# First gate tiles of the mixture among MLA's last steps, and other places for its blocks between mLSTM's and RWKV's products

**Profiler page.** How to read it: one execution, slowest core, us unless ns; L and a number is a source line. 1 busy time by engine, 2 the same in 40 slices (tenths; PEclk the granted TensorE clock), 3 DMA queues, 4 the chain that set the end, 5 groups by cost and what they waited for, 6 DMA issues and landing times.

```text
span 1937.6 us, 27707 instructions
## 1 busy us (share of the span) xinstructions
PE 1828.2 (94%) x11116; PEld 1354.7 (70%) x11116; DVE 575.2 (30%) x1316; ACT 446.2 (23%) x963; POOL 112.6 (6%) x190
## 2 busy tenths in 40 slices
PE   6999799999999899999999997899999998999997
PEld 5576466777766677777766765677777676777775
DVE  1331246341203334330044213453411122533301
ACT  2233223122112331111131332231321222311100
POOL 1002100000001110000010030000100010100000
PEclk9999879999999999999999998699999999999999
DMA  8513303137335534333164133031454364333431
GB/s 295 180 54 79 128 33 111 49 106 293 117 148 195 222 116 144 137 131 134 47 247 152 39 83 120 22 128 50 165 196 152 131 251 170 127 131 130 139 127 47
DMA packets 67058, 257.84 MB, mean 133 GB/s; under 512 B 8561, under 2 KB 36658, under 8 KB 39666
## 3 DMA queue, kind: packets, MB, share of 16 engines
q1 hardware_dynamic: 55154, 201.62, 29.8%
q0 software_dynamic: 11360, 54.21, 7.5%
q10 hardware_dynamic: 416, 0.25, 0.0%
HBM read 246.85 MB, written 9.19 MB: 132 GB/s over the span
## 4 chain that ended last, share of the span: by engine, by line
PE 89%; DVE 4%; issue 3%; ACT 3%; DMA 1%; SPq 0%; DVEq 0%; POOL 0%; ACTq 0%; POOLq 0%
PE banks L784 39%; PE banks L813 17%; PE banks L735 7%; PE banks L768 6%; PE banks L791 5%; PE banks L732 4%; PE banks L842 3%; PE banks L740 3%; PE banks L1030 1%; DVE o_branches L1861 1%; PE banks L1406 1%; PE banks L1001 1%; PE banks L1425 1%; DMA weight_ring<-in_w 1%; DVE x_residual L1861 1%
## 5 line engine op out<-in xcount | busy, mean ns | idle before, releaser
L784 PE MATMUL banks<-h_normed,weight_ring 128*128 128x288 f32 x1888 | 459.4, 407 | 1.1 <-ACT h_normed L1488 1.1
L784 PEld LDWEIGHTS banks<-h_normed,weight_ring 128*128 128x128 f32 x1888 | 359.2, 190 | 99.8 <-ACT h_normed L1488 1.5
L813 PE MATMUL banks<-h_normed,weight_ring 128*128 128x288 f32 x1024 | 288.4, 430 | 7.5 <-ACT values_by_token L1651 7.4
L813 PEld LDWEIGHTS banks<-h_normed,weight_ring 128*128 128x128 f32 x1024 | 198.6, 199 | 68.0 <-ACT values_by_token L1651 10.2
L784 PE MATMUL banks<-work,weight_ring 128*128 128x288 f32 (+1 forms) x960 | 226.8, 399 | 1.8 <-issue 1.8
L784 PEld LDWEIGHTS banks<-work,weight_ring 128*128 128x128 f32 x960 | 182.5, 190 | 45.8 <-issue 2.6
L1488 ACT ACTIVATE work<-banks 128x512 f32<-128x512 f32 (+8 forms) x204 | 93.8, 460 | 286.0 <-PE banks L740 77.3
L768 PE MATMUL banks<-h_normed,weight_ring 128*128 128x288 f32 x480 | 123.8, 410 | 0.0
L1861 DVE TENSOR_TENSOR squares<-squares 128x288 f32<-128x288 f32 (+2 forms) x40 | 20.3, 508 | 329.4 <-ACT squares L1526 329.2
L768 PEld LDWEIGHTS banks<-h_normed,weight_ring 128*128 128x128 f32 x480 | 88.7, 190 | 30.7 <-issue 9.2
L842 PE MATMUL banks<-h_normed,weight_ring 128*128 128x288 f32 x288 | 80.7, 440 | 25.2 <-DMA weight_ring<-in_w 18.7
(11 more groups left out here) (300 smaller groups left out, 1733.2 us busy)
## 6 DMA issues: line engine op xcount, KB each, us to landing
weight_ring<-in_w SPq DMA_DIRECT2D x172, 1024.0 KB, 4.8
work<-in_mem_k POOLq DMA_DIRECT2D x12, 1024.0 KB, 11.1
work<-in_mem_v POOLq DMA_DIRECT2D x12, 1024.0 KB, 9.5
work<-in_pool SPq DMA_DIRECT2D x128, 80.0 KB, 2.0
weight_ring<-in_pool SPq DMA_DIRECT2D x64, 80.0 KB, 2.0
projected<-in_mem_k POOLq DMA_DIRECT2D x4, 1024.0 KB, 22.7
projected<-in_mem_v POOLq DMA_DIRECT2D x4, 1024.0 KB, 6.1
weight_ring<-in_pool POOLq DMA_DIRECT2D x32, 80.0 KB, 2.2
```

The lines of the kernel that those rows point to most:

```text
L784: last = mm(ps[:, bank, 0:width], block_of(first + k), rhs(k), start=k == 0, stop=k == n - 1)
L813: last = mm(ps[:, BANK[g], 0:N], block_of(t[2] + k), H[:, k, :] if t[0] == "gate" else O[:, 2 * n + k, :], start=k == 0, stop=k == t[3] - 1)
```

**Timings so far.**

- median of 3 runs: 1941.77 us (1938.07 to 1952.65)
- profiled execution's own time: 1939.52 us
- its span: 1937.6 us
- TensorE busy: 1828.2 us (94%)
- VectorE, ScalarE, GpSimd busy: 575.2, 446.2, 112.6 us
- mean granted TensorE clock: 0.965
- chain that ended last: PE 89%, DVE 4%, issue 3%, ACT 3%, DMA 1%

**Reference program.**

```python
h = _rms_norm(x, lp['norm_pre_mix'])
proj = h @ lp['w_in']
p_gla, p_mla, p_rwkv, p_mlstm, p_gate = _split_cols(proj, PROJ_SIZES)
...   # o_gla, o_mla, o_rwkv, o_mlstm: (rows, 256) each
branches = jnp.stack([o_gla, o_mla.astype(f32), o_rwkv, o_mlstm], axis=2).astype(dt)
up = jnp.einsum('btnc,ncd->btnd', branches, lp['w_branch'])
gates = jax.nn.sigmoid(p_gate.reshape(bsz, T, N_BRANCH, D_MODEL))
mixed = jnp.sum(gates * up, axis=2) @ lp['w_out']
```

**Change tried.** It puts 11 blocks of the mixture between the steps of MLA's last pair, and so moves the counts up to 74 ahead; from `mix(82)` on they stand as before, but for blocks that now stand inside two loops of RWKV-7's sample part. Gates 0, 1 and 4 are evicted raw and get their sigmoid in place later. Three `up_out` stand ahead of the wait for `ml_num` instead of further back.

```diff
 LOG_EXP, SILU, SIGMOID, GELU = "natural_log_exp_and_others", "silu_and_others", "sigmoid_and_others", "gelu_and_others"
+MADE_LATER = (0, 1, 4, 6, 7)
...
         (1, "halo first_scaled ca_ot"),
-        (2, "gate_made ca_max ca_o ca_oc ca_p ca_pn ca_pt ca_ptc ca_s conv_halo mla_max mla_ol mla_olc mla_p mla_pn mla_pt mla_ptc mla_s"),
+        (5, "gate_made"),
+        (2, "ca_max ca_o ca_oc ca_p ca_pn ca_pt ca_ptc ca_s conv_halo mla_max mla_ol mla_olc mla_p mla_pn mla_pt mla_ptc mla_s"),
         (3, "rw_bg rw_bgc rw_pair rw_pairm"),
...
        turn(ps[0:NS, 2, 2 * P:3 * P], m_po).then_inc(S("mla_pt_s"), 1)
+       if g == NB // 2 - 1:
+           mix(8)
        pe.wait_ge(*at("mla_pts", g + 1))
...
    g = NB // 2 - 1
+   mix(2)
    maxima(g)
+   mix(3)
    maxima_back(g)
+   mix(6)
    attend(g)
+   mix(10)
    outputs(g)
+   mix(11)
    pe.wait_ge(*at("mla_ols", NB // 2))
...
-   mix(4)
+   mix(13)
    pe.wait_ge(*at("ml_exp"))
...
    last.then_inc(S("ml_turned"), 1)
-   mix(12)
+   mix(20)
    pe.wait_ge(*at("ml_k"))
    for h in range(4):
-       mix((12, 14, 14, 16)[h])
+       mix((20, 20, 22, 24)[h])
        if h >= 2:
...
        put(out[:, 0:P], lhs(den, h, 0, P), l_w[:, h, 0:P])
-   mix(18)
+   mix(26)
    for den, h, r, hp, out in sums:
        put(out[:, P:TP], lhs(den, h, 0, P), l_w[:, h, P:TP])
-   mix(20)
+   mix(28)
    for den, h, r, hp, out in sums:
        add(out[:, P:TP], lhs(den, h, 1, P), l_w[:, h, 256:384])
-   mix(22)
+   mix(30)
    for den, h, r, hp, out in sums:
        put(out[:, TP:N], lhs(den, h, 2, NS), l_w[0:NS, h, 384:416])
-   mix(24)
+   mix(32)
    for b in range(NB):
-       if b == 4:
-           mix(26)
+       if b % 2 == 0 and b:
+           mix(32 + b)
        for den, h, r, hp, out in sums:
...
        put(ps[r, 1 + hp, :], l_kw[s, 2, h * 64:(h + 1) * 64], l_vb[s, h % 2, :])
+   mix(40)
    pe.wait_ge(*at("ml_dc"))
...
    last.then_inc(S("ml_ds"), 1)
+   mix(46)
    pe.wait_ge(*at("ml_h"))
...
    last.then_inc(S("ml_mean"), 1)
-   mix(30)
+   mix(48)
    pe.wait_ge(*at("ml_sq"))
...
    last.then_inc(S("ml_ss"), 1)
-   mix(46)
+   mix(56)
...
    last.then_inc(S("rw_kks"), 1)
-   mix(56)
+   mix(66)
...
    last.then_inc(S("rw_gated"), 1)
-   mix(66)
+   mix(74)
    pe.wait_ge(*at("rw_bp"))
...
    for b in range(NB):
+       if b == 4:
+           mix(160)
        for h, r, hp in halves:
...
    last.then_inc(S("rw_u"), 1)
-   mix(160)
+   mix(164)
    pe.wait_ge(*at("rw_uc", 5))
...
    for b in range(NB):
+       if b == 4:
+           mix(170)
        for h, r, hp in halves:
...
+   def gates_made(*raw):
+       for gate in raw:
+           step(A(gate, gate, ACT.Sigmoid), "gate_made")
    def gate_out(later=False):
...
+   raw_gates = [gate_out(later=True), gate_out(later=True)]
    wait("ml_gw")
...
    tables(SIGMOID)
-   gate_out()
-   gate_out()
+   gates_made(*raw_gates)
    wait("rw_pm")
...
    gate_out()
+   gate_out()
    tables(LOG_EXP)
+   raw_gates = [gate_out(later=True)]
    wait("ml_c")
...
    tables(SIGMOID)
-   gate_out()
-   gate_out()
+   gates_made(*raw_gates)
...
        step(A(r_a[:, hp, :], ps[:, 2 + hp, 0:N], ACT.Sigmoid, bias=V("a0", hp)), "rw_sig" if hp else None)
+   gate_out()
    tables(LOG_EXP)
...
    tables(SIGMOID)
-   for gate in raw_gates:
-       step(A(gate, gate, ACT.Sigmoid), "gate_made")
-   gate_out()
+   gates_made(*raw_gates)
    gate_out()
...
        wait("gemm_done", g + 1)
-       if k in (5, 6):
-           wait("gate_made", k - 4)
+       if k in MADE_LATER:
+           wait("gate_made", MADE_LATER.index(k) + 1)
        else:
...
    copy(l_h, ps[:, 1:3, 0:N], "ml_em")
+   for i in range(3):
+       up_out()
    wait("ml_num")
...
    tt(l_h, ps[:, 4:6, 0:N], l_den, MUL, "ml_h")
-   up_out()
    wait("ml_mean")
    stt(l_h, ps[:, 4:6, 0:N], -1.0 / 64, l_h, MUL, ADD, "ml_c")
-   up_out()
    wait("ml_ds")
...
        tt(smp(a), bc(smp(b)[:, :, TS - 1:TS], [P, NB, TS]), smp(b), SUB, "rw_cum" if hp == 1 else None)
-   up_out()
    wait("rw_inv")
```

**Forecast.** TensorE, busy for 94% of the span, was taken to set the pace where the change acts. Net 3 us idle time plus some 4 us clock make 7 us a layer, 14 us in two: 1928 us from 1941.8, range 1910 to 1943.

**After the run.** Change in run time: -1.3%.

| | before | after |
|---|---|---|
| median of 5 runs | 1941.77 us (1938.07 to 1952.65) | 1916.41 us (1908.42 to 1925.31) |
| ratio to before, 95% interval | | 0.9872 (0.9842 to 0.9902) |
| profiled execution's own time, span | 1939.52, 1937.6 us | 1909.92, 1908.0 us |
| mean granted clock of the span | 0.965 | 0.978 |
| PE busy, DVE busy | 1828.2, 575.2 us | 1811.6, 575.1 us |

A forecast was written before the change was run, and what follows sets the result against it.

The forecast's parts named there:

- both sources of the gain: From MLA's last steps through mLSTM: idle time covered, 7 us a layer, and a low clock avoided, some 4 us a layer.
- The loss that was set against them: At RWKV's start, 12 blocks fewer as cover: waits of about 4 us a layer come back, leaving idle time net 3 us.
- Idle time, put at 7 us a layer: MLA's tail and the waits before mLSTM's norm and the bonus: denser filler covers TensorE's waits, 7 us won.
- Waits of 4 us a layer to come back at RWKV's start: Between mLSTM's end and the bonus products: 12 blocks fewer, VectorE already last there, so about 4 us of waits return.
- The clock, put at 4 us a layer: Tail and mLSTM's end: denser filler keeps the clock up for about half of such time, some 4 us a layer.
- The strongest way to the other side: Tail clock stays low, 11 blocks cost 0.4 us more each, RWKV's start loses 7 us: about 4 us lost a layer, 1950 us.

The follow-up runs named there:

- second comparison: The unaltered change run again on one chip, beside 12 runs of the kernel before (median 1939.54 us): 1917.47 us, ratio 0.9880 (0.9845 to 0.9914).

**Why the direction held, and which steps of the prediction failed.**

The forecast was 1928 us (1910 to 1943), 14 us faster; measured were 1916.41 us, 25 us faster, ratio 0.9872 (0.9842 to 0.9902), and 1917.47 us, 22 us faster, in a second comparison. The direction and both sources of the gain were right. The loss that was set against them did not come, the clock's part was put too small, and the chances gave 0.62 to a change within 1% and only 0.33 to what came.

**The main cause.** The moved blocks of 128x288 do two things at once: they fill TensorE's waits in MLA's last steps (the tail) and in mLSTM, and they stand between products so small that the granted clock falls among them. In the stages between MLA's tail and RWKV's first pair products, both layers together, TensorE's idle time fell from 28.1 to 12.3 us, and its busy time for the same products from 208.5 to 194.0 us. A second profile of the change has the same idle time and 196.1 us busy. The clock's part was tried apart. With 11 spare products a layer in the tail and no block moved, the kernel took 1933.18 us against 1940.75. Useless work made it 7.6 us faster, and the mean granted clock went from 0.963 to 0.969. With the filler of mLSTM's loop of 64x4 products mostly behind the loop instead of spread through it, the kernel took 1931.11 us, losing over half of the gain with 1.6 us more of waits a layer; in that loop 64 tiny matmul instructions then took 3.58 us instead of 2.20. The idle time's part shows in the tail. Without the 11 blocks there, all else as in the change, the kernel took 1929.17 us against 1917.47, and TensorE's idle time over the span was 107.9 us against 96.1.

**Idle time, put at 7 us a layer: about right.** The tail's 5.97 us of waits fell to 0.38, and the 3.04 us ahead of mLSTM's norm to 0.63 with 0.73 behind it. In the stages, 7.4 us went in the first layer and 8.4 in the second.

**Waits of 4 us a layer to come back at RWKV's start: the step that failed.** It was argued that 12 blocks fewer stand between mLSTM's end and the bonus products, and that VectorE came last there. None came back: from the norm's means to RWKV's first pair products the waits were 1.6 us a layer before and 1.85 after, and TensorE's wait of 1.02 us for VectorE ahead of the bonus products was gone. VectorE had not been late by itself. It had waited 3.77 us for sums that TensorE issued only behind 16 blocks of filler, and 1.61 us for an up tile behind others; after the change the first of these waits is 0.57 us, and the up tile is taken elsewhere. The operation that waited for those sums began 15.9 us after the norm's first product before, and 10.5 us after it in the change. The filler was part of the chain that it was said to cover. The row that misled was the wait of 1.02 us, read without asking what VectorE had waited for. The stage fell from 37.3 to 26.3 us, 20 blocks fewer making about 10 us of that. What the up tile's new place brought by itself was not tried.

**The clock, put at 4 us a layer: too small.** The busy time for equal work in the stages fell by 7.2 us a layer in the first profile and 6.2 in the second. Part of that is luck of the execution: over the whole span, busy time fell by 16.6 us in the first profile and by 5.6 in the second, while idle time fell by 13.0 and 13.3. An estimate from these idle times and the measured gains of 25 and 22 us leaves 9 to 12 us for the clock. The mean clock points the same way. Over 37 runs of the kernel before, it goes from 0.958 to 0.968 and the time falls with it, from about 1947 to 1934 us, by a fitted 1.5 us for each 0.001. The change raised the mean clock by 0.0105 in the second comparison, 15.5 us by that slope. That is likely too much, as stretches of waiting at the low clock lower the mean too; for the change without its tail filler the slope gives 12.4 us, where 10.4 were measured.

The clock fell in busy stretches too. In the kernel before, over ten microseconds in which TensorE was busy throughout, on mostly small products such as 64x4, the granted clock was 0.50, the lower of its two levels (1.2 GHz), and the engine had been on 64x4 products before it fell. With the spare products, which add activity and nothing else, the first layer's tail ran at 0.93 after 0.71. The Trainium skill, "TensorE: Matmul & The Clock Gate", section "What's actually happening", says that the throttled state is the default and that activity releases it; the spare products agree with it. The Trainium skill, same title, section "Why this matters for your kernels", warns of idle gaps between bursts; the tail before had 6.9 us without a matmul in 20 at a clock of 0.72, which agrees, while the ten busy microseconds had no such gap.

**What the prediction had no term for.** First, the parts do not add. The tail filler alone, for whose waits the sum had a term, gave nothing (1941.49 against 1940.75 us): idle time in the stages fell by 6.7 us, but its blocks were missing at mLSTM's start, where a wait of 2.70 us came up and the stage's clock fell from 0.76 to 0.63 in the first layer and 0.72 to 0.62 in the second, and busy time rose by 12.3 us. Behind the larger counts it was worth 11.7 us. Second, a part may be lost again behind the stages. Outside them, the profiled executions of the kernels with the old end of RWKV took 1699.0 to 1702.5 us (three kernels), those with the change's end 1701.7 to 1711.0 us (five profiles, mean 1707). A wait of 0.96 us in each layer and one of 0.55 us in the first are new there in both profiles of the change, right where two blocks each were moved into RWKV's two sample loops; the rest is time at the lower clock at varying places. That end was not tried by itself, so this stays open.

**The strongest way to the other side** had the tail's clock stay low and more cover lost, for 1950 us. Where the tail filler stood alone, the tail's clock did stay low (0.75 and 0.80), but what cancelled the gain there was mLSTM's. In the change, whose larger counts put blocks back there, mLSTM's clock was 0.81 and 0.93 in one profile, 0.71 and 0.87 in the other.

**What to carry to other kernels.**

Filler between small matmuls is worth two things, the wait that it covers and the clock that it keeps up; spread it evenly through runs of tiny products, and when it is taken from a later place, see what that place then lacks. Before cover is counted as lost, look at what the other engine waits for: if it waits for TensorE behind the filler, fewer blocks shorten the chain. Spare products with nothing moved tell the clock's share from the idle time's in one kernel.

**What the runs showed of the hardware that was not expected.**

A useless matmul can pay: 22 more products of 128x128 by 128x288 in a span of 1940 us made it 7.6 us shorter. The granted clock can fall with no idle time at all: in the kernel before TensorE was busy for 10.00 us of 10 at a clock of 0.50.

It need not fall on the same products each time. These are the same six products of 64x256 in mLSTM, in the first and in the second layer of the profile after:

```profile
247.48 1.89 PE L738 MATMUL banks<-projected 64*128 64x256 f32 x6
...
1195.09 1.09 PE L738 MATMUL banks<-projected 64*128 64x256 f32 x6
```

In the first layer, TensorE was busy without a gap for 4.9 us ahead of them, and from them on for 12.7 us at 0.50; in the second, the same products ran at 1.00. What decided between the two was not found.

One program's time follows its mean granted clock from run to run closely, with a correlation of -0.95 over 37 runs, so that a single trace of a stage can mislead: between two traces of one program, taken on two chips, mLSTM's stage differed by up to 6.6 us (49.68 and 56.26), the sum over six stages by up to 4.6.
